# Six small moves in a two-layer attention encoder on eight cores: x chunk 1 in halves, rest chunks every two steps, a weight split two steps later, and the order of evictions and turned tiles in layer two

## The edit

It has six places:

1. x chunk 1 too is loaded and split in two halves by columns (`X_PARTS` is one more; the counts of `xT_lo` for which PE and SP wait are renumbered). There is one more DMA, one more cast and one more subtraction.
2. `REST_EVERY` goes from 3 to 2: rest chunk k is split at T = 9 + 2k instead of 9 + 3k.
3. The first half of layer one's first k unit waits for the x chunks alone, the second half for the rest chunks as before.
4. The split of `out_piece(2)` moves from T = `A_PROJ` + 3 to `A_PROJ` + 5, behind that step's y chunk, on ACT and DVE.
5. In the first output's held pieces, PE does pieces 13 and 14 of tiles 5 and 0 before it waits for piece 15.
6. In layer two, `unit_out` and `group_out` on ACT, and `gate_out` and `group_rope` on DVE, stand ahead of the step's events.

```diff
--- before.py
+++ after.py
@@ -78,10 +78,10 @@
 X_STAGES, REST_STAGES = 6, 2
 REST = COLS - LOCAL
 
-X_PARTS = KC + 1
-X_LOADS = (None,) * 7 + (0, 1)
-X_STEPS = (None,) * 3 + (0, 1, 2, 3, 4, 5)
-REST_AT, REST_EVERY = 9, 3
+X_PARTS = KC + 2
+X_LOADS = (None,) * 8 + (0, 1)
+X_STEPS = (None,) * 4 + (0, 1, 2, 3, 4, 5)
+REST_AT, REST_EVERY = 9, 2
 CONSTANTS_AT, SPILL_AT = 24, 29
 
 
@@ -743,7 +743,9 @@
 
         def x_chunk(p):
 
-            return max(p - 1, 0) if p < X_PARTS else p - X_PARTS
+            if p >= X_PARTS:
+                return p - X_PARTS
+            return p // 2 if p < 4 else p - 2
 
         def x_arrived(p):
 
@@ -753,7 +755,7 @@
 
         def x_columns(p):
 
-            return (slice(0, HL), slice(HL, LOCAL))[p] if p < 2 else (
+            return (slice(0, HL), slice(HL, LOCAL))[p % 2] if p < 4 else (
                 slice(0, LOCAL) if p < X_PARTS else slice(LOCAL, COLS))
 
         def x_source(p):
@@ -964,7 +966,7 @@
 
             def load_x(p):
                 if x_chunk(p) >= X_STAGES:
-                    sp.wait_ge(xT_lo, x_chunk(p) - X_STAGES + 2)
+                    sp.wait_ge(xT_lo, 2 * (x_chunk(p) - X_STAGES + 1))
                 nc.sync.dma_start(x_source(p), x_cols[:, x_chunk(p), x_columns(p)]).then_inc(x_in[p], 16)
 
             def load_rest(k):
@@ -998,13 +1000,14 @@
             load_x(1)
             nc.sync.dma_start(raw[:, 0, HALF:D], weights[0, :, HALF:D]).then_inc(raw_in[0], 16)
             load_x(2)
+            load_x(3)
             load_piece(1)
-            load_x(3)
+            load_x(4)
             load_piece(2)
-            load_x(4)
             load_x(5)
+            load_x(6)
             load_piece(3)
-            load_x(6)
+            load_x(7)
             load_piece(4)
             for T in range(A_STEPS):
                 for n in splits.get(("A", T), ()):
@@ -1188,7 +1191,7 @@
                 if part == 0:
                     pe.wait_ge(w_lo, unit.piece + 1)
                     if layer == 0 and unit.kind == "k" and unit.index == 0:
-                        pe.wait_ge(xT_lo, X_PARTS + KC)
+                        pe.wait_ge(xT_lo, X_PARTS + (KC if unit.half else 0))
                     if layer == 1 and U < UA + 2:
                         pe.wait_ge(*x1_low_done(LESS_ON_PE[-1], 1))
                         pe.wait_ge(*x1_low_done(LATE if unit.half else 2, 1))
@@ -1348,10 +1351,10 @@
                 if k == KC - 1:
                     units.sort(key=lambda u: u[0])
                 for U, unit in units:
-                    if k > 0:
-                        pe.wait_ge(xT_lo, k + 2)
+                    if k > 1:
+                        pe.wait_ge(xT_lo, k + 3)
                     elif U < 2:
-                        pe.wait_ge(xT_lo, unit.half + 1)
+                        pe.wait_ge(xT_lo, 2 * k + unit.half + 1)
                     first = k % 2 * HALF + U // 2 * DH
                     mm = halves(BANKS[U][:, 0:HL], pair(w_of(n), slice(first, first + DH)),
                                 columns(unit, 0, k), k == 0, k == KC - 1)
@@ -1445,15 +1448,25 @@
                                 mm.then_inc(branch, 1)
                     mm.then_inc(branch if last else piece_done, 1)
 
+                def held_part(m, t):
+                    for j in range(2):
+                        e = 2 * (m - per_half) + j
+                        mm = branch_part(1, t, e, out_weights(m, j), False, e == NE - 1)
+                    return mm
+
+                for m in range(PIECES_OUT_A - held, PIECES_OUT_A - 1):
+                    pe.wait_ge(w_lo, out_piece(m) + 1)
+                    for t in TILE_ORDER[:2]:
+                        held_part(m, t)
+                pe.wait_ge(w_lo, out_piece(PIECES_OUT_A - 1) + 1)
                 for n, t in enumerate(TILE_ORDER):
-                    for m in range(PIECES_OUT_A - held, PIECES_OUT_A):
-                        if n == 0:
-                            pe.wait_ge(w_lo, out_piece(m) + 1)
-                        for j in range(2):
-                            e = 2 * (m - per_half) + j
-                            mm = branch_part(1, t, e, out_weights(m, j), False, e == NE - 1)
-                        if t == LATE and m < PIECES_OUT_A - 1:
-                            mm.then_inc(piece_done, 1)
+                    if n < 2:
+                        mm = held_part(PIECES_OUT_A - 1, t)
+                    else:
+                        for m in range(PIECES_OUT_A - held, PIECES_OUT_A):
+                            mm = held_part(m, t)
+                            if t == LATE and m < PIECES_OUT_A - 1:
+                                mm.then_inc(piece_done, 1)
                     if t == TOKEN_TILES - 1:
                         mm.then_inc(last_done, 1)
                     else:
@@ -1863,6 +1876,7 @@
                 x_high_of(1)
                 weight_high(0)
                 x_high_of(2)
+                x_high_of(3)
                 weight_high(1)
                 for T in range(A_STEPS):
                     if T == KEYS_AT:
@@ -1900,7 +1914,7 @@
                         sparse_rest(due[0])
                     for e in early_at(T, EARLY_SPLIT):
                         y_high(e)
-                    if T == A_PROJ + 3:
+                    if T == A_PROJ + 5:
                         weight_high(out_piece(AHEAD))
 
             def memory_high(i):
@@ -2056,12 +2070,12 @@
 
             def second_layer_steps():
                 for T in range(B_STEPS + 1):
-                    for key in events.get(("B", T - 1), ()):
-                        event_high(key)
                     due = at_step(T, "evict", 1)
                     if due is not None:
                         unit_out(*due, 1)
                     group_out(T)
+                    for key in events.get(("B", T - 1), ()):
+                        event_high(key)
                     due = at_step(T, "split", 1)
                     if due is not None:
                         split_high(*due, 1)
@@ -2216,6 +2230,7 @@
                 x_low_of(1)
                 weight_low(0)
                 x_low_of(2)
+                x_low_of(3)
                 weight_low(1)
                 dve.wait_ge(zeroed, 2)
                 for T in range(A_STEPS):
@@ -2524,14 +2539,14 @@
                     j = job_at(T, "mask")
                     if j is not None:
                         b_mask(j)
-                    for key in events.get(("B", T - 1), ()):
-                        event_low(key)
                     due = at_step(T, "evict", 1)
                     if due is not None and due[1].kind == "g":
                         gate_out(*due, 1)
                     for j in HEAD_JOB:
                         if T == B_BASE[j] + 8:
                             group_rope(j)
+                    for key in events.get(("B", T - 1), ()):
+                        event_low(key)
                     j = job_at(T, "sums")
                     if j is not None:
                         class_sums(j)
```

## The computation

```python
# layer i: one projection gives mixer q/k/v, memory queries and a gate
q, k = apply_rope(q, pos), apply_rope(k, pos)
# layer one (A): windowed grouped-query attention, |t - s| <= 128, a sink logit per head
o = band_attention(qg, k, v, A_WINDOW, sink=s)
# layer two (B): dilated windows (128, 1), (512, 4), (2048, 16), combined by their softmax denominators
wts = jax.nn.softmax(jnp.stack(lses), axis=0)
# both: heads and memory heads concatenated, times SiLU(gate), output projection
# x <- layer_norm(ALPHA * x + branch)
```

## Where the time went without the edit

| | us |
|---|---|
| median of 3 runs | 1010.71 |
| lowest and highest | 1009.15, 1024.72 |
| the profiled execution | 1010.31 |
| span of its slowest core (4) | 1008.5 |
| spans of the other cores | 1003.7 to 1007.0 |

### Its profile

One profiled execution on the slowest core, in us unless ns is written; L12 is line 12 of the kernel. 1 busy time (PEld: TensorE's weight loads), 2 busy tenths in 40 slices (PEclk: granted clock), 3 DMA queues, 4 the chain that ended last, 5 costly groups with the idle time before them and its releaser, 6 DMA issues.

```text
span 1008.5 us, 16353 instructions; the slowest of 8 cores (1003.7 to 1008.5 us)
## 1 busy us (share of the span) xinstructions
PE 994.5 (99%) x6080; PEld 921.2 (91%) x6080; DVE 692.0 (69%) x1618; ACT 462.5 (46%) x956; POOL 21.2 (2%) x31
## 2 busy tenths in 40 slices
PE   8999999999999999999999999999999999999997
PEld 8988999999999999999987777899999999999985
DVE  4567557777676577657863334977777787777787
ACT  4554444543453354335543122375545455455554
POOL 0000000000000000000000001200000000000000
PEclk9999999999999999999999999999999999999999
DMA  9584122111111111122336542464444544334353
GB/s 253 160 235 136 56 78 71 45 54 57 57 57 57 57 45 69 44 76 85 112 121 199 178 150 88 154 216 140 144 132 143 167 148 148 145 126 126 125 167 126
DMA packets 37742, 119.62 MB, mean 119 GB/s; under 512 B 4528, under 2 KB 7088, under 8 KB 37664
## 3 DMA queue, kind: packets, MB, share of 16 engines
q1 hardware_dynamic: 37664, 118.58, 37.1%
HBM read 108.34 MB, written 10.04 MB: 117 GB/s over the span
## 4 chain that ended last, share of the span: by engine, by line
PE 89%; DVE 4%; DMA 2%; issue 2%; ACT 2%; POOL 1%; SPq 0%; DVEq 0%; ACTq 0%
PE proj L1171 18%; PE proj L1173 18%; PE proj L1172 18%; PE out L1172 4%; PE out L1173 4%; PE out L1171 4%; PE scores L1171 4%; PE scores L1173 4%; PE scores L1172 4%; PE turn L1252 3%; DMA work<-x_cols 2%; PE out L1659 1%; PE out L1278 1%; PE turn L1618 1%; DVE w_ops L2081 1%
## 5 line engine op out<-in xcount | busy, mean ns | idle before, releaser
L1171 PE MATMUL proj<-ops,w_ops 128*128 128x344 f32 (+2 forms) x928 | 311.6, 336 | 3.1 <-DVE ops L2081 2.8
L1173 PE MATMUL proj<-ops,w_ops 128*128 128x344 f32 (+2 forms) x928 | 305.9, 330 | 0.0
L1172 PE MATMUL proj<-ops,w_ops 128*128 128x344 f32 (+2 forms) x928 | 305.1, 329 | 0.0
L2081 DVE SCALAR_TENSOR_TENSOR w_ops<-raw,w_ops 128x1024 fp32r<-128x1024 f32 (+1 forms) x130 | 157.3, 1214 | 114.7 <-ACT w_ops L1756 109.2
L1756 ACT CAST w_ops<-raw 128x1024 fp32r<-128x1024 f32 (+1 forms) x129 | 134.6, 1047 | 126.1 <-PE turn L1418 43.7
L1171 PEld LDWEIGHTS proj<-ops,w_ops 128*128 128x128 f32 x928 | 174.7, 188 | 10.0 <-issue 4.4
L1173 PEld LDWEIGHTS proj<-ops,w_ops 128*128 128x128 f32 x928 | 174.5, 188 | 5.6
L1172 PEld LDWEIGHTS proj<-ops,w_ops 128*128 128x128 f32 x928 | 175.0, 189 | 5.0
L1828 ACT CAST ops<-turn 128x448 fp32r<-128x448 f32 (+3 forms) x96 | 35.5, 383 | 87.4 <-PE turn L1252 87.0
L1849 ACT ACTIVATE work<-work,soft 128x385 f32<-128x385 f32 (+2 forms) x96 | 56.9, 592 | 31.6 <-DVE soft L2116 29.2
L2108 DVE COPY work<-sinks_neg 128x1 f32<-128x1 f32 (+1 forms) x72 | 10.7, 149 | 71.8 <-PE scores L1173 71.7
(11 more groups left out here) (307 smaller groups left out, 2018.9 us busy)
## 6 DMA issues: line engine op xcount, KB each, us to landing
raw<-weights SPq DMA_DIRECT2D x153, 512.0 KB, 4.0
work<-weights SPq DMA_DIRECT2D x14, 512.0 KB, 4.0
y_scratch<-work SPq DMA_DIRECT2D x16, 344.0 KB, 2.2
stage<-y_scratch SPq DMA_DIRECT2D x8, 344.0 KB, 3.6
work<-y_scratch SPq DMA_DIRECT2D x8, 344.0 KB, 3.6
work<-x_rows SPq DMA_DIRECT2D x1, 2560.0 KB, 11.9
x_scratch<-work SPq DMA_DIRECT2D x5, 512.0 KB, 3.2
work<-x_cols SPq DMA_DIRECT2D x7, 344.0 KB, 9.2
```

Of the source, the lines that this page charges most:

```text
L1171: nc.tensor.matmul(dst, l[0], r[0], start=start, stop=False, **kw)
L1172: nc.tensor.matmul(dst, l[0], r[1], start=False, stop=False, **kw)
L1173: return nc.tensor.matmul(dst, l[1], r[0], start=False, stop=stop, **kw)
L2081: return nc.vector.scalar_tensor_tensor(out=dst, in0=a, scalar=1.0, in1=b, op0=ALU.mult, op1=op)
```

## Timing with the edit

The kernel needs nearly the same time, 0.46% more.

| | kernel before | changed kernel |
|---|---|---|
| median, us | 1010.22 (6 runs) | 1015.66 (6 runs) |
| ratio to before, 95% interval | | 1.0046 (1.0031 to 1.0061) |
| span of a core, mean over undisturbed cores | 1005.5 (30 other runs) | 1011.1 (8 runs) |

The change makes the kernel slower by 0.46%, 4.6 us: less than the 2% of the chances, but clear of its own interval. The forecast was 1012.1 with a range of 1007.3 to 1015.4. The median of all six runs lies 0.3 us above that range; 1010.22 times the ratio, 1014.9, lies inside it.

A forecast was written before the change was run, and what follows sets the result against it. PE was taken as busy nearly the whole span, so only its waits count. Core 2's 1006.4 us plus 2.05 (parts 1 and 2) and 1.4 (parts 3 to 5) gave a span of 1009.9, 1012.1 against the median; range 1007.3 to 1015.4.

The forecast's parts named there:

- T=24: Start of the memory values: PE waits for the fourth key split behind all rest chunks, 4.35 us on core 2.
- the chain: Rest chunks 3, 5 and 7, each a transfer, cast and subtraction, then the key split: from 43.55 to 64.9 us.
- e=4: Early output at A_PROJ+5 needing out_piece(2): new wait 2.9 us, net +2.2 us on all cores, saved 0.74 included.
- The held pieces' wait: PE's wait for piece 15 before tile 5's second-last pair, 0.79 us real, goes: -0.8 us.
- Layer two: The unit copy's wait at 972.60, 0.57 us real, goes, a longer one at 977: net 0, bounds -0.9 and +1.0.
- Part 1: x chunk 1 in halves: PE starts it sooner, gain 0.8 us on core 2 and 2.6 on core 4.
- the case of short transfers: Rival: rest transfers are short, so no wait of the memory values; 1008.0 us against the median, chance 0.17.
- part 2: Rest chunks every two steps, weaker k unit wait: net +2.85 us on core 2; core 4 -0.5 with x chunk 1's gain.
- a rival of 1.5 us a piece: Clock falls behind the new gaps at 515 and T=24: 1013.6 us with one, 1015.1 with both, chance 0.28.
- core 4's fall: Clock at 1.2 GHz behind core 4's 2.1 us gap at x chunk 1, costing 1.5 us; held against the clock rival.
- The core-by-core sum: Spans from one profiled execution plus each core's terms: core 2 1009.9 us, core 4 1009.4; the slowest decides.
- the k unit's wait and the 0.44 before the scores: Waits at T=32 and before the first scores, 1.08 and 0.44 us real on core 2, 1.27 in all on core 4.

The follow-up runs named there:

- e4: Kernel before with rest chunks every 2 steps instead of 3, nothing else: mean span 2.7 ± 0.4 us above the kernel before, time ratio 1.0025.
- e9: Changed kernel with memory key splits ahead of rest chunks on ACT and DVE: mean span 2.4 ± 0.6 us above the kernel before, time ratio 1.0114.
- e1: Changed kernel with out_piece(2) split at A_PROJ+3 again: mean span 0.7 ± 0.3 us above the kernel before, time ratio 1.0043.
- e3: Changed kernel with REST_EVERY 3 and out_piece(2) split at A_PROJ+3 again: mean span 1.8 ± 0.2 us under the kernel before.
- e10: Changed kernel with REST_EVERY 3, out_piece(2) cast at A_PROJ+3, subtracted at A_PROJ+4: mean span 2.5 ± 0.5 us under the kernel before, time ratio 0.9986.
- e11: e10 with the norm rows' copies moved from T=24 to T=40: mean span 2.1 ± 0.5 us under the kernel before, time ratio 1.0070.
- e12: e10 with rest chunks split at T = 9, 11, 14, 17, 20, 22, 25, 28: mean span 2.5 ± 0.5 us under the kernel before.

## Review

### Why the prediction was right, and where it fell short

**The mechanisms.** The two new waits stand where the prediction put them, for its reasons. T=24: forecast 4.35 us on core 2 and 3.4 on core 4, measured 3.0 to 4.6 on four cores; e4 and e9 show pace and queue as the cause. From the end of chunk 1's split to the start of the memory values the chain was put at 21.4 us and took 19.9 to 21.4. e=4: forecast 2.9, measured 2.89. The held pieces' wait went, forecast 0.8, and the adds came 0.9 sooner. Layer two: forecast 0 with the wait moved to the next turned tile, measured -0.4 ± 0.4 with 0.57 and 0.48 turned into 0.89.

**Part 1** was mis-sized: gain forecast 0.8 us, and 2.6 on a core like core 4; from the first projection to the first memory key the undisturbed cores took 31.6, 32.2, 32.1 and 32.2 us before and 31.4, 31.1, 31.7 and 31.7 after, a gain of 0.5 on average. The prediction also called the end of rest chunk 1's split unchanged and still took part 1's gain off the sum; with that end fixed the wait at T=24 would have ended at the same moment and the gain couldn't have counted. It did count, because the split moved with PE: it began at 42.35, 43.52, 42.97 and 43.34 before and at 42.38, 42.34, 42.63 and 42.98 after, 0.5 us sooner on average. That was luck in the sum. Two slips are small: core 4's gain is 2.75 by its own numbers (17.5 less 14.75), not 2.6, and the case of short transfers takes 1.7 and 1.5 us for old waits that are 1.5 and 1.27 in part 2.

**The step that failed is the clock's place in the sum.** The prediction summed waits at full clock to 1012.1 and left the fall of the clock to a rival of 1.5 us a piece and 0.28, 1015.1 with both. That rival happened: seven falls behind the eight new waits of the four undisturbed cores, 1.4 to 2.8 us each, 3.2 us per core. The undisturbed executions gave 1013.2 to 1015.9, outside the 1010.5 to 1013 that the forecast itself was given and about the rival's 1013.6 to 1015.1; the stated range held because it was drawn to take in the rival. The argument against it (that core 4's fall was a matter of the kernel's start) was wrong. The nearest row, a gap of 2.1 us with a fall, should have been carried into gaps of 3 and 4.

**The core-by-core sum** took one execution for a property. Of fifteen undisturbed executions of the kernel before beside e1 to e4, core 4 was the slowest in none; cores 1, 6 and 7 were in three each, 0, 2 and 3 in two each. Of thirteen on another chip it was the slowest in one. The wait at x chunk 1 and its fall of the clock are chance, and so was core 4's -0.5 in part 2. What could be said was a mean and the distance to the slowest of eight.

**That the k unit's wait and the 0.44 before the scores "both go"** was right in the changed kernel, since PE comes late there, and wrong as a gain of the edit: in e3, e10 and e11 the time waits at the first scores.

### What to carry to other kernels

Before an operation is moved back in an in-order queue, list who asks for its result first and when; the place between two consumers that serves both may be one instruction wide, and may differ from engine to engine (e10). A faster pace of loads through a ring is worth nothing when their splits stand in the same queue ahead of something that is wanted soon. Where PE is busy nearly all the time, price a new wait of 2 us and more with the clock's fall behind it.

### What was not expected of the hardware

Over all profiled executions, 76 waits of PE of 1.0 us or more were found behind the first chunk on cores with a mean clock above 0.99. Behind none of the 40 shorter than 1.9 us did the clock fall. It fell behind 5 of the 10 between 1.9 and 2.8 us, behind 16 of the 19 of 2.9 us, and behind all 7 above 3.0. The cost was 1.4 to 1.6 us in 25 of these 28 falls and 2.6 to 2.8 in the three others, 1.7 in the mean.

In e10 the last rest chunk, 224 KB with nine further transfers issued right behind it, took 6.6 to 8.45 us from issue to landing on the eight cores, where the rest chunks ahead of it took 3.4 to 6.3. In e12, asked for two steps sooner, it took 4.6 to 5.3 us on the four undisturbed cores.
